# Delta rule in a hybrid decoder layer: small inverse blocks turned by VectorE in place of TensorE

## The chip, the cores and the metric
One Trainium2 chip (trn2), all 8 cores, one launch. The time is the device time of the slowest core in microseconds. Every core computes the delta rule of all heads over all 512 tokens and keeps the outputs of its own 64 tokens.

## What is computed
The layer is a LayerNorm, a mixing block (8 heads of a gated delta rule, 4 of stick-breaking attention, 4 of attention over a memory), an output projection with a LayerNorm, and a mixer that gathers for each token 128 experts' rows, `u` and `v`. Everything is float32. What matters here is the delta rule. For one head with queries, keys and values `q, k, v` and gates `g`, `beta`:

```
lower = strictly_lower(k_beta @ k.T * decay)
a_mat = lower + I
u = solve(a_mat, v_beta);  w = solve(a_mat, k_beta * exp(g))
for each chunk:
    v_new = u - w @ S
    o = (q * exp(g)) @ S + qk @ v_new
    S = S * exp(g_last) + (k * exp(g_last - g)).T @ v_new
```

## The kernel before, in words
All heads of the delta rule run in one phase, `delta_net`. It takes chunks of 128 tokens, four a head, side by side in tiles of 128x512. The triangular matrix of each chunk is inverted by doubling blocks: with `X` the inverse of the diagonal blocks of size s, those of size 2s are `X + mask(X L X)`. The kernel holds the inverse twice, `inv` and its transpose `inv_t`, as TensorE wants its stationary operand turned. `low_t` is the negated lower part, turned; `prod` (it shares the memory of `v_new`, and has that name in the profile) holds the masked product; `level_mask` holds the masks.

A head (`turn(h)` on each engine) has seven levels. Level 0 needs no product: VectorE masks `low_t` (L1505) and adds the identity (L1506). Levels 1 to 5 each do: TensorE multiplies `low_t` by `inv` into bank 2 (L1213), VectorE masks it into `prod` (L1515), TensorE multiplies `prod` by `inv_t` into bank 5 (L1221), VectorE adds it to `inv_t` (L1524). Then `inv` is made anew from `inv_t`: TensorE turns the four 128x128 chunks against the identity into bank 3 (L1230), VectorE copies bank 3 to `inv` (L1539). After level 5 only the upper left 64x64 quarters are turned (L1232, copied at L1536) and the lower right ones are copied unturned (L1534). Level 6 works on quarters (L1215, L1517, L1223, L1526). After the levels come `w_t` (L1240, copied by ScalarE), and a chain over the four chunks with the state: L1250, L1252, L1259 on TensorE, L1572, L1576, L1579 on VectorE.

TensorE's work is one order written by hand. Between its own steps stand places, `fill(n)`: each takes the next n matmuls of a stream. The stream is first the projections of heads 1 to 7 (L336, split in high and low parts, K and V; L345, plain, Q and Z; 128 places a head), then the output mix of the heads that are done (`mix`, L1161; 112 places), whose block of head 6 first waits for that head's gated output (`s_ot`). 31 places run ahead of head 0. `FILLS[h]` lists how many places stand at each step of head h; a head has 128 of them (head 6: 106, head 7: 103). At every wait of TensorE the queue stands, and with it the stream.

VectorE's work is an order by hand too. Besides the levels it does the convolutions and activations of the next head, `lower(n)` (n pieces of 128x512 that split a weight unit into its low part, L313; in head 7 two or three at each step), `norm(h - 1)` (L1467) and `apply_gate(h - 1)` (L1477 to L1480) of the head before. Between the two stands TensorE's `turn_outputs(h - 1)` (L1187), which turns the normed output of the head before. A `wait_ge` on a semaphore that VectorE itself signals keeps an instruction from reading what the one before has not yet written.

ScalarE makes the high parts of the split weights (L298) and takes projections from PSUM; GpSimd makes small powers; SyncE loads weight units of 1 MB each as their slots come free. After the delta rule follow `mix_out` (L1767, L1774), the queries (L1729) and, from about 795 us on, the gather of expert rows (L2069), which lasts to the end.

Of the kernel before, what the change touches and what calls it, by code (L numbers as in the profile page):

```python
# [26 lines left out]
P = 128  # L27
# [13 lines left out]
LEVELS = 7  # L41
PH, KEYS, TOPK = 8, 128, 16
# [80 lines left out]
FILLS = [[6] + [5] * 16 + [5] * 2 + [4] + [3, 4, 3, 4, 3, 4, 3] + [2, 2]] * (GH - 2)  # L123
FILLS += [[6] + [5] * 16 + [5] * 2 + [2] + [1] * 7 + [1, 0], [3] + [2] * 2 + [4, 5] * 7 + [4] * 2 + [4] + [3] * 7 + [0]]
# [839 lines left out]
def delta_net(core):  # L964
# [7 lines left out]
    with phase(nc) as ctx:  # L972
# [55 lines left out]
        s_x_mm, s_x, s_xt_mm, s_xt = sem("inv_mm"), sem("inv_ready"), sem("inv_t_mm"), sem("inv_t_ready")  # L1028
# [25 lines left out]
        def quarter(tile, n, half):  # L1054

            return tile[0:P // 2, n * P + half * (P // 2):n * P + (half + 1) * (P // 2)]

# [39 lines left out]
        def _(pe):  # L1097
# [91 lines left out]
            def turn(h):  # L1189
# [17 lines left out]
                for lv in range(LEVELS):  # L1207
                    if lv:
                        fill(next(places))
                        pe.wait_ge(s_x, (LEVELS - 1) * h + lv)  # L1210
# [5 lines left out]
                        mm.then_inc(s_prod_mm, 1)  # L1216
                        fill(next(places))
# [7 lines left out]
                    if lv < TOP:  # L1225
                        fill(next(places))
                        pe.wait_ge(s_xt, LEVELS * h + lv + 1)
                        for n in range(TB):
                            if lv + 1 < TOP:
                                mm = pe.transpose(chunk(bank[:, 3, :], n), chunk(inv_t, n), core.ident[:, :])  # L1230
                            else:
                                mm = pe.transpose(quarter(bank[:, 3, :], n, 0), quarter(inv_t, n, 0), core.ident[0:P // 2, 0:P // 2])  # L1232
                        mm.then_inc(s_x_mm, 1)
                    if lv == 0 and h:
                        turn_outputs(h - 1)
# [167 lines left out]
        def _(dve):  # L1403
# [87 lines left out]
            def turn(h):  # L1491
# [9 lines left out]
                for lv in range(LEVELS):  # L1501
                    if lv == 0:
# [4 lines left out]
                        lower(1 if more else 3)  # L1507
                        if h:
                            norm(h - 1)
                        dve.wait_ge(s_turned_k, h + 1)  # L1510
                        dve.tensor_tensor(blocks(k_beta[:, :]), blocks(bank[:, 6, :]), over_columns(now[:, C_BETA_EXP, :]), ALU.mult).then_inc(s_taken, 1)
                    else:
                        dve.wait_ge(s_prod_mm, (LEVELS - 1) * h + lv)
                        if lv < TOP:
                            dve.tensor_tensor(blocks(prod[:, :]), blocks(bank[:, 2, :]), over_blocks(level_mask[:, lv, :]), ALU.mult).then_inc(s_prod, 1)  # L1515
                        else:
                            dve.tensor_copy(quarters(prod, 0), quarters(bank[:, 2, :], 0)).then_inc(s_prod, 1)  # L1517
                        if not more:
# [6 lines left out]
                        else:  # L1525
                            dve.tensor_copy(quarters(inv_t, 1), quarters(bank[:, 5, :], 1)).then_inc(s_xt, 1)  # L1526
                    if not more:
# [3 lines left out]
                    if lv + 1 == TOP:  # L1531

                        dve.wait_ge(s_xt, LEVELS * h + lv + 1)
                        dve.tensor_copy(quarters(inv, 1), inv_t[P // 2:P, :].rearrange("p (b a n) -> p b a n", b=TB, a=2)[:, :, 1, :])  # L1534
                        dve.wait_ge(s_x_mm, (LEVELS - 1) * h + lv + 1)
                        dve.tensor_copy(quarters(inv, 0), quarters(bank[:, 3, :], 0)).then_inc(s_x, 1)  # L1536
                    elif lv + 1 < TOP:
                        dve.wait_ge(s_x_mm, (LEVELS - 1) * h + lv + 1)
                        dve.tensor_copy(inv[:, :], bank[:, 3, :]).then_inc(s_x, 1)  # L1539
                    if lv == 0 and h:  # L1540
                        apply_gate(h - 1)
# [629 lines left out]
```

## Time and profile before
| what | value |
|---|---|
| median of 3 runs | 1219.03 us (1216.6 to 1219.58) |
| profiled execution, its own time | 1221.57 us |
| its span, core 4, the slowest | 1219.9 us |
| spans of the 8 cores | 1196.2 to 1219.9 us |
| TensorE busy (matmuls) | 781.4 us, 64% of the span |
| VectorE busy | 803.7 us, 66% |
| DMA | 243.87 MB, mean 200 GB/s |

The profile is of one execution, on the slowest of its cores. The span runs from its first to its last instruction. Busy shares are means over stages with different limits: up to about 345 us come the embedding, the memory and attention heads, then the delta rule to about 766 us, then the experts. A start-to-start distance of two instructions on an engine is what the first one costs the queue; the durations overlap in the pipeline and are longer.

### The profile page before, as it was taken

What the parts mean: (1) busy time and instruction counts of PE and PEld (TensorE: products, weight loads), DVE (VectorE), ACT (ScalarE), POOL (GpSimd) and SP (SyncE); (2) the same over time, 40 slices, a digit from 0 to 9 for tenths busy, and PEclk for the clock granted to TensorE, in tenths of its full rate; (3) what the DMA queues carried; (4) which work ended last, traced back from release to release, by engine and by line L of the source; (5) the groups of instructions that cost most, each with busy time, mean ns of one, the idle gap of its engine ahead of it and who ended that gap; (6) DMA issues with size and microseconds to landing.
All of it is one profiled execution on the core that took longest, in us unless ns stands there. A gap on an engine that the chain in (4) does not pass through costs nothing. (4 is left out here: it accounts for less than half of the span.)

```text
span 1219.9 us, 11782 instructions; the slowest of 8 cores (1196.2 to 1219.9 us)
## 1 busy us (share of the span) xinstructions
PE 781.4 (64%) x4534; PEld 653.6 (54%) x4534; DVE 803.7 (66%) x1392; ACT 212.2 (17%) x377; POOL 361.4 (30%) x238
## 2 busy tenths in 40 slices
PE   3669999999899999999999989796000000000001
PEld 1669888886688888888888756575000000000000
DVE  6991100111456776767767698488798989989778
ACT  1444212122312121211212143111010010100000
POOL 3572333124000010100101010067636558366300
PEclk9877788899899999999999999999555555555556
DMA  7628331340431313213131499779999999999994
GB/s 240 212 92 270 139 131 42 104 138 20 145 100 54 110 44 139 81 67 113 44 138 60 159 295 341 263 254 316 335 344 335 334 345 341 339 334 339 335 341 163
DMA packets 38811, 243.87 MB, mean 200 GB/s; under 512 B 4801, under 2 KB 9185, under 8 KB 9441
## 3 DMA queue, kind: packets, MB, share of 16 engines
q0 software_dynamic: 18432, 134.23, 32.3%
q1 hardware_dynamic: 16626, 107.05, 26.3%
q10 hardware_dynamic: 3696, 1.84, 0.7%
q8 instruction: 36, 0.59, 0.2%
q14 instruction: 21, 0.17, 0.0%
HBM read 242.03 MB, written 1.06 MB: 199 GB/s over the span
## 5 line engine op out<-in xcount | busy, mean ns | idle before, releaser
L1910 PE MATMUL bank<-acc,both 128*64 128x512 f32 x8 | 5.3, 818 | 358.8 <-DVE acc L2026 358.8
L1910 PEld LDWEIGHTS bank<-acc,both 128*64 128x64 f32 x8 | 1.4, 188 | 362.0 <-issue 361.3
L336 PE MATMUL bank<-act_hi,w_hi 128*128 128x512 f32 x384 | 171.3, 446 | 2.1 <-PEq L175 2.1
L336 PE MATMUL bank<-act_lo,w_hi 128*128 128x512 f32 x384 | 164.9, 429 | 0.0
L336 PE MATMUL bank<-act_hi,w_lo 128*128 128x512 f32 x384 | 164.7, 429 | 0.0
L345 PEld LDWEIGHTS bank<-act_own,w_raw 128*128 128x128 f32 x768 | 126.2, 206 | 15.4 <-issue 1.7
L345 PE MATMUL bank<-act_own,w_raw 128*128 128x64 f32 (+1 forms) x768 | 120.5, 275 | 1.3 <-PEq L175 1.3
L1673 POOL TENSOR_TENSOR inv_norm<-sq_sum,half_neg 128x5 f32<-128x5 f32 x8 | 9.6, 1202 | 345.0 <-DVE sq_sum L1441 345.0
L305 POOL TENSOR_TENSOR w_lo<-w_raw,w_hi 128x2048 fp32r<-128x2048 f32 (+1 forms) x18 | 75.4, 4188 | 67.6 <-ACT w_hi L298 67.5
L336 PEld LDWEIGHTS bank<-act_hi,w_hi 128*128 128x128 f32 x384 | 76.9, 200 | 15.8 <-issue 6.3
L2026 DVE SCALAR_TENSOR_TENSOR acc<-w_raw,weights,acc 128x2048 f32<-128x2048 f32 x35 | 82.2, 2348 | 1.0
L336 PEld LDWEIGHTS bank<-act_lo,w_hi 128*128 128x128 f32 x384 | 76.8, 200 | 10.8 <-issue 2.0
L336 PEld LDWEIGHTS bank<-act_hi,w_lo 128*128 128x128 f32 x384 | 76.6, 200 | 11.0 <-issue 1.0
L2069 POOL DMA_INDIRECT w_raw<-in_peer_v,expert x35 | 56.2, 1606 | 44.4 <-DVE acc L2026 35.5
L298 ACT ACTIVATE w_hi<-w_raw 128x2048 fp32r<-128x2048 f32 x33 | 62.8, 1905 | 23.3 <-DMA w_raw<-in_w_mem_kv 21.4
L2010 DVE SCALAR_TENSOR_TENSOR act_lo_raw<-act_lo_raw,h 128x2048 f32<-128x2048 f32 x21 | 48.1, 2288 | 10.4 <-DMA act_lo_raw<-in_peer_u,expert 10.3
L1927 ACT ACTIVATE dots<-dots 128x4 f32<-128x4 f32 x16 | 3.3, 206 | 296.4 <-DVE w_hi_raw L2010 83.5
L893 DVE COPY att_o<-bank 64x256 f32<-64x256 f32 x4 | 1.7, 417 | 78.8 <-PE bank L770 78.8
L2026 DVE SCALAR_TENSOR_TENSOR acc<-act_hi_raw,weights,acc 128x2048 f32<-128x2048 f32 x21 | 49.3, 2348 | 0.8
L1524 DVE TENSOR_TENSOR inv_t<-inv_t,bank 128x512 f32<-128x512 f32 x40 | 27.5, 687 | 30.4 <-PE bank L1221 30.2
L336 PE MATMUL bank<-mem_hi,w_hi 128*128 128x256 f32 x128 | 39.9, 312 | 10.8 <-DVE mem_lo L628 7.0
L2069 POOL DMA_INDIRECT act_hi_raw<-in_peer_v,expert x21 | 34.9, 1661 | 36.6 <-DVE acc L2026 30.2
(351 smaller groups left out, 1876.9 us busy)
## 6 DMA issues: line engine op xcount, KB each, us to landing
w_raw<-in_w_gdn SPq DMA_DIRECT2D x32, 1024.0 KB, 9.1
w_raw<-in_w_att SPq DMA_DIRECT2D x16, 1024.0 KB, 10.8
w_raw<-in_w_out SPq DMA_DIRECT2D x12, 1024.0 KB, 10.4
w_raw<-in_w_mem_kv SPq DMA_DIRECT2D x8, 1024.0 KB, 10.5
w_raw<-in_peer_wq SPq DMA_DIRECT2D x6, 1024.0 KB, 15.7
act_lo_raw<-in_w_out SPq DMA_DIRECT2D x4, 1024.0 KB, 11.4
act_lo_raw<-in_peer_wq SPq DMA_DIRECT2D x4, 1024.0 KB, 15.8
act_hi_raw<-in_peer_wq SPq DMA_DIRECT2D x4, 1024.0 KB, 18.4
```

Of the source, the lines that this page charges most:

```text
L298: act.activation(self.parts(c)[0], self.slot(c), ACT.Copy).then_inc(self.s_hi, 1)
L305: eng.tensor_tensor(lo[:, cols], self.slot(c)[:, cols], hi[:, cols].bitcast(F32), ALU.subtract).then_inc(self.s_lo, PIECES)
L336: mm = pe.matmul(out, w, x, start=(m == 0), stop=(m == SPLIT_MM - 1))
L345: mm = pe.matmul(out, self.slot(c)[:, k * P:(k + 1) * P], x[:, k, :], start=(k == 0), stop=(k == PLAIN_MM - 1))
L893: dve.tensor_copy(o[:, :, :], O_PS).then_inc(s_o_sb, 1)
L1524: dve.tensor_tensor(inv_t[:, :], inv_t[:, :], bank[:, 5, :], ALU.add).then_inc(s_xt, 1)
L1673: pool.tensor_tensor(inv_norm[:, :], sq_sum[:, :], core.half_neg[:, :], ALU.pow).then_inc(s_inv_norm, 1)
L1910: pe.matmul(bank[0:OWN, 4 + d, :], core.both[:, 0:OWN], cols(acc, d), start=True, stop=True).then_inc(s_folded, 1)
L1927: act.activation(dots[:, here], dots[:, here], ACT.Gelu).then_inc(s_gelu, 1)
L2010: dve.scalar_tensor_tensor(out=x, in0=x, scalar=1.0, in1=h1[:, :], op0=ALU.mult, op1=ALU.mult, accum_out=dots[:, e:e + 1]).then_inc(s_dot, 1)
L2026: dve.scalar_tensor_tensor(out=acc[:, some], in0=V_PLACES[e % V_SLOTS][0][:, some], scalar=weights[:, e:e + 1], in1=acc[:, some], op0=ALU. ...
L2069: pool.indirect_dma_start(tile, None, dram[table], bass.IndirectOffsetOnAxis(ap=expert[:, e:e + 1], axis=0)).then_inc(landed[e % len(place ...
```

## The change
VectorE has an operation that turns each 32x32 square of a tile where it stands. While the inverse's blocks are no larger than 32 (after levels 0 to 4), turning each square alone turns the whole, and one such operation from `inv_t` to `inv` replaces TensorE's four transposes and VectorE's copy. After level 5 the blocks are 64, but their diagonal squares have not changed: only the square above the diagonal of the upper left quarter is turned, to its place below the diagonal; the lower right quarters are copied as before. VectorE waits for its own signal `s_xt` ahead of each. The semaphore `s_x_mm` goes, and `s_x` counts seven signals a head.

The stream's places are merged: two a level (8 and 7; in head 7, 6 and 6) where there were three (5, 5, 5; in head 7, 4 and 5 by turns), with the same sum a head. `turn_outputs(h - 1)` moves behind the first product of level 1, `apply_gate(h - 1)` behind VectorE's mask of level 1, and VectorE's transpose of level 0 stands ahead of `lower`, `norm` and `k_beta`, where the copy stood behind them.

```diff
--- before.py
+++ after.py
@@ -39,6 +39,7 @@
 TAPS = 4
 PAD = TAPS - 1
 LEVELS = 7
+SQUARE = 32
 PH, KEYS, TOPK = 8, 128, 16
 EXPERTS = KEYS * KEYS
 HALVES = P // OWN
@@ -120,8 +121,8 @@
 
 
 
-FILLS = [[6] + [5] * 16 + [5] * 2 + [4] + [3, 4, 3, 4, 3, 4, 3] + [2, 2]] * (GH - 2)
-FILLS += [[6] + [5] * 16 + [5] * 2 + [2] + [1] * 7 + [1, 0], [3] + [2] * 2 + [4, 5] * 7 + [4] * 2 + [4] + [3] * 7 + [0]]
+FILLS = [[6] + [8, 7] * 6 + [4] + [3, 4, 3, 4, 3, 4, 3] + [2, 2]] * (GH - 2)
+FILLS += [[6] + [8, 7] * 6 + [2] + [1] * 7 + [1, 0], [3] + [6, 6] * 5 + [8, 7] + [4] + [3] * 7 + [0]]
 
 SHARED, SHARE = range(2, UNITS_MEM), 1408
 
@@ -1025,7 +1026,7 @@
         s_diff, s_exp, s_exp_run, s_decay, s_decay_le = sem("log_decay"), sem("decay_exp"), sem("run_exp"), sem("decay"), sem("decay_masked")
         s_q_run, s_turned_k, s_turned_v, s_kk, s_qk = sem("q_decayed"), sem("k_turned"), sem("v_turned"), sem("kk_ready"), sem("qk_ready")
         s_low, s_prod_mm, s_prod = sem("low_ready"), sem("prod_mm"), sem("prod_ready")
-        s_x_mm, s_x, s_xt_mm, s_xt = sem("inv_mm"), sem("inv_ready"), sem("inv_t_mm"), sem("inv_t_ready")
+        s_x, s_xt_mm, s_xt = sem("inv_ready"), sem("inv_t_mm"), sem("inv_t_ready")
         s_taken, s_w_mm, s_w = sem("kv_scaled"), sem("w_mm"), sem("w_ready")
         s_v_mm, s_v, s_s_mm, s_s = sem("v_new_mm"), sem("v_new_ready"), sem("state_mm"), sem("state_ready")
         s_o_mm, s_o, s_o_sq, s_ms, s_rstd, s_on, s_o_turned, s_ot = (
@@ -1054,6 +1055,10 @@
         def quarter(tile, n, half):
 
             return tile[0:P // 2, n * P + half * (P // 2):n * P + (half + 1) * (P // 2)]
+
+        def beside(rows, i):
+
+            return rows.rearrange("p (b a n) -> p b a n", b=TB, n=SQUARE)[:, :, i, :]
 
         def quarters(tile, half):
             return tile[0:P // 2, :].rearrange("p (b a n) -> p b a n", b=TB, a=2)[:, :, half, :]
@@ -1207,13 +1212,15 @@
                 for lv in range(LEVELS):
                     if lv:
                         fill(next(places))
-                        pe.wait_ge(s_x, (LEVELS - 1) * h + lv)
+                        pe.wait_ge(s_x, LEVELS * h + lv + (lv == TOP))
                         for n in range(TB):
                             if lv < TOP:
                                 mm = pe.matmul(chunk(bank[:, 2, :], n), chunk(low_t, n), chunk(inv, n), start=True, stop=True)
                             else:
                                 mm = pe.matmul(quarter(bank[:, 2, :], n, 0), quarter(low_t, n, 1), quarter(inv, n, 0), start=True, stop=True)
                         mm.then_inc(s_prod_mm, 1)
+                        if lv == 1 and h:
+                            turn_outputs(h - 1)
                         fill(next(places))
                         pe.wait_ge(s_prod, (LEVELS - 1) * h + lv)
                         for n in range(TB):
@@ -1222,17 +1229,6 @@
                             else:
                                 mm = pe.matmul(quarter(bank[:, 5, :], n, 1), quarter(prod, n, 0), quarter(inv, n, 1), start=True, stop=True)
                         mm.then_inc(s_xt_mm, 1)
-                    if lv < TOP:
-                        fill(next(places))
-                        pe.wait_ge(s_xt, LEVELS * h + lv + 1)
-                        for n in range(TB):
-                            if lv + 1 < TOP:
-                                mm = pe.transpose(chunk(bank[:, 3, :], n), chunk(inv_t, n), core.ident[:, :])
-                            else:
-                                mm = pe.transpose(quarter(bank[:, 3, :], n, 0), quarter(inv_t, n, 0), core.ident[0:P // 2, 0:P // 2])
-                        mm.then_inc(s_x_mm, 1)
-                    if lv == 0 and h:
-                        turn_outputs(h - 1)
                 fill(next(places))
                 pe.wait_ge(s_xt, LEVELS * (h + 1))
                 pe.wait_ge(s_taken, 4 * (h + 1))
@@ -1504,17 +1500,14 @@
                         dve.wait_ge(s_low, h + 1)
                         chain.link(dve.tensor_tensor(blocks(inv_t[:, :]), blocks(low_t[:, :]), over_blocks(level_mask[:, 0, :]), ALU.mult))
                         dve.tensor_tensor(blocks(inv_t[:, :]), blocks(inv_t[:, :]), over_blocks(core.ident[:, :]), ALU.add).then_inc(s_xt, 1)
-                        lower(1 if more else 3)
-                        if h:
-                            norm(h - 1)
-                        dve.wait_ge(s_turned_k, h + 1)
-                        dve.tensor_tensor(blocks(k_beta[:, :]), blocks(bank[:, 6, :]), over_columns(now[:, C_BETA_EXP, :]), ALU.mult).then_inc(s_taken, 1)
                     else:
                         dve.wait_ge(s_prod_mm, (LEVELS - 1) * h + lv)
                         if lv < TOP:
                             dve.tensor_tensor(blocks(prod[:, :]), blocks(bank[:, 2, :]), over_blocks(level_mask[:, lv, :]), ALU.mult).then_inc(s_prod, 1)
                         else:
                             dve.tensor_copy(quarters(prod, 0), quarters(bank[:, 2, :], 0)).then_inc(s_prod, 1)
+                        if lv == 1 and h:
+                            apply_gate(h - 1)
                         if not more:
                             lower(2 if lv < TOP else 3)
                         elif lv in (1, 3, 4, 5):
@@ -1524,21 +1517,26 @@
                             dve.tensor_tensor(inv_t[:, :], inv_t[:, :], bank[:, 5, :], ALU.add).then_inc(s_xt, 1)
                         else:
                             dve.tensor_copy(quarters(inv_t, 1), quarters(bank[:, 5, :], 1)).then_inc(s_xt, 1)
+                    if lv + 1 == TOP:
+
+
+                        dve.wait_ge(s_xt, LEVELS * h + lv + 1)
+                        dve.transpose(beside(inv[SQUARE:2 * SQUARE, :], 0), beside(inv_t[0:SQUARE, :], 1)).then_inc(s_x, 1)
+                        dve.tensor_copy(quarters(inv, 1), inv_t[P // 2:P, :].rearrange("p (b a n) -> p b a n", b=TB, a=2)[:, :, 1, :]).then_inc(s_x, 1)
+                    elif lv + 1 < TOP:
+
+                        dve.wait_ge(s_xt, LEVELS * h + lv + 1)
+                        dve.transpose(inv[:, :], inv_t[:, :]).then_inc(s_x, 1)
+                    if lv == 0:
+                        lower(1 if more else 3)
+                        if h:
+                            norm(h - 1)
+                        dve.wait_ge(s_turned_k, h + 1)
+                        dve.tensor_tensor(blocks(k_beta[:, :]), blocks(bank[:, 6, :]), over_columns(now[:, C_BETA_EXP, :]), ALU.mult).then_inc(s_taken, 1)
                     if not more:
                         lower(2 if 0 < lv < TOP else 3)
                     elif lv == 3:
                         lower(1)
-                    if lv + 1 == TOP:
-
-                        dve.wait_ge(s_xt, LEVELS * h + lv + 1)
-                        dve.tensor_copy(quarters(inv, 1), inv_t[P // 2:P, :].rearrange("p (b a n) -> p b a n", b=TB, a=2)[:, :, 1, :])
-                        dve.wait_ge(s_x_mm, (LEVELS - 1) * h + lv + 1)
-                        dve.tensor_copy(quarters(inv, 0), quarters(bank[:, 3, :], 0)).then_inc(s_x, 1)
-                    elif lv + 1 < TOP:
-                        dve.wait_ge(s_x_mm, (LEVELS - 1) * h + lv + 1)
-                        dve.tensor_copy(inv[:, :], bank[:, 3, :]).then_inc(s_x, 1)
-                    if lv == 0 and h:
-                        apply_gate(h - 1)
                     if not more and 0 < lv < TOP:
                         lower(2)
                     if not more and lv in (1, 4):
```

## Rows read from the trace of the kernel before
**Rows 1.** The page's 40 slices: busy tenths of the DMA engines.
```profile
DMA  7628331340431313213131499779999999999994
```

**Rows 2.** The list of cores: span and mean granted clock.
```profile
core 4: 1219.9 us, clock 0.807
...
core 6: 1196.2 us, clock 0.833
```

**Rows 3.** L1505 on core 4: duration ns min/median/max, first and last start.
```profile
L1505 DVE TENSOR_TENSOR inv_t<-low_t,level_mask x8: 691/692/693, 349.3 to 708.8; 128x512 f32<-128x512 f32 x8
```

**Rows 4.** The same of core 6.
```profile
L1505 DVE TENSOR_TENSOR inv_t<-low_t,level_mask x8: 691/692/693, 326.1 to 685.4; 128x512 f32<-128x512 f32 x8
```

**Rows 5.** Busy time of each engine in a middle and the last head, core 4.
```profile
452.80:504.20 51.40, 50.98 (x337) 43.74 (x336) 35.55 (x80) 9.34 (x22) 3.83 (x4) 1.00 0.24 88
709.00:760.00 51.00, 45.48 (x254) 33.36 (x253) 45.90 (x85) 15.93 (x9) 0.00 (x0) 1.00 0.95 314
```

**Rows 6.** Timeline, TensorE, levels 1 to 3 of head 2 (start, us, instruction).
```profile
459.50 0.60 PE L1230 MATMUL bank<-ident,inv_t 128*128 128x128 f32 x4
459.86 0.48 PE L336 MATMUL bank<-act_hi,w_lo 128*128 128x512 f32 x1
460.17 0.39 PE L336 MATMUL bank<-act_hi,w_hi 128*128 128x512 f32 x1
460.40 0.40 PE L336 MATMUL bank<-act_lo,w_hi 128*128 128x512 f32 x1
...
465.14 0.61 PE L1230 MATMUL bank<-ident,inv_t 128*128 128x128 f32 x4
...
469.57 0.48 PE L336 MATMUL bank<-act_hi,w_lo 128*128 128x512 f32 x1
```

**Rows 7.** Timeline, TensorE, level 5 of head 2.
```profile
481.79 0.33 PE L345 MATMUL bank<-act_own,w_raw 128*128 128x64 f32 x2
482.05 0.41 PE L1232 MATMUL bank<-ident,inv_t 64*64 64x64 f32 x4
482.39 0.50 PE L336 MATMUL bank<-act_lo,w_hi 128*128 128x512 f32 x1
482.73 0.40 PE L336 MATMUL bank<-act_hi,w_lo 128*128 128x512 f32 x1
```

**Rows 8.** Timeline, TensorE, level 0 of head 3 to its first product.
```profile
504.01 0.48 PE L336 MATMUL bank<-act_hi,w_lo 128*128 128x512 f32 x1
504.50 0.66 PE L1230 MATMUL bank<-ident,inv_t 128*128 128x128 f32 x4
505.29 0.27 PE L1187 MATMUL bank<-ident,gdn_o 64*128 64x64 f32 x1
...
506.68 1.11 PE L1213 MATMUL bank<-inv,low_t 128*128 128x128 f32 x8
```

**Rows 9.** Timeline, VectorE, level 3 of head 2 and level 0 of head 3.
```profile
469.85 0.69 DVE L1524 TENSOR_TENSOR inv_t<-inv_t,bank 128x512 f32<-128x512 f32 x1 [0.74 <-PE bank L1221]
470.46 0.68 DVE L313 TENSOR_TENSOR w_lo<-w_raw,w_hi 128x512 fp32r<-128x512 f32 x1
...
503.03 0.69 DVE L1505 TENSOR_TENSOR inv_t<-low_t,level_mask 128x512 f32<-128x512 f32 x1
503.75 0.69 DVE L1506 TENSOR_TENSOR inv_t<-inv_t,ident 128x512 f32<-128x512 f32 x1
```

**Rows 10.** Groups of VectorE: xcount | busy us, mean ns of one | idle before.
```profile
L1539 DVE COPY inv<-bank 128x512 f32<-128x512 f32 x40 | 27.5, 687 | 19.9 <-PE bank L1230 19.9
...
L1536 DVE COPY inv<-bank 64x256 f32<-64x256 f32 x8 | 3.3, 416 | 2.9 <-PE bank L1232 2.9
```

**Rows 11.** Timeline, VectorE, level 0 and 1 of head 7.
```profile
715.10 0.27 DVE L1477 SCALAR_TENSOR_TENSOR y_z<-bank,gdn_norm_w,y_z 128x64 f32<-128x64 f32 x1
...
716.42 0.69 DVE L1515 TENSOR_TENSOR v_new<-bank,level_mask 128x512 f32<-128x512 f32 x1 [0.57 <-PE bank L1213]
...
718.37 0.69 DVE L1524 TENSOR_TENSOR inv_t<-inv_t,bank 128x512 f32<-128x512 f32 x1
```

## The prediction
> **What bounds the kernel now.** I read the slices first. From the 28th of 40 slices on the DMA engines are at nine tenths without a break until the last slice [rows 1]: that is the gather of expert rows, bound by transfers. The change does not touch it, so the first question is whether it moves with what stands ahead of it. The list of cores answers that: core 6 ends 23.7 us before core 4 [rows 2], and its first mask of the delta rule (L1505) starts at 326.1 us where core 4's starts at 349.3 us, 23.2 us earlier [rows 3, 4]. A core that is early in the delta rule is early by the same amount at the end. So a microsecond of the delta rule is a microsecond of the run.
>
> The same two rows give the head: L1505 comes eight times from 349.3 to 708.8 us, so a head takes 359.5 / 7 = 51.36 us. In one such stretch TensorE is busy 50.98 of 51.40 us and VectorE 35.55, at granted clock 1.00; in the stretch of the last head VectorE has 45.90 of 51.00 and TensorE 45.48, with the DMA engines at 0.95 [rows 5]. **TensorE's instruction order sets heads 0 to 6, VectorE's sets head 7.** In heads 0 to 6 each wait of TensorE is filled with places of the stream, so removed instructions shorten the head only if the places left still cover the waits.
>
> **What a turn costs TensorE.** At a middle level the turn starts at 459.50 and the next stream matmul at 459.86, which is 0.36; that matmul then takes 0.31 to the next one where the usual distance is 0.23 [rows 6]. One turn thus costs 0.36 + 0.08 = 0.44 us. A whole level is 5.64 (459.50 to 465.14), with 15 places. The two matmul groups take 0.81 each (the second ends its issue at 469.57) and each of three groups costs 0.08 behind it, so a place is (5.64 - 0.36 - 1.62 - 0.24) / 15 = 0.228.
> - Levels 1 to 4: 4 x 0.44 = 1.76 us per head.
> - Level 5, the turn of 64x64 quarters: from 481.79 to 482.39 are 0.60, of which 0.17 belong to the place before, and the matmul behind it is 0.11 slow (0.34 for 0.23) [rows 7]: 0.54, taken as 0.53.
> - Level 0: VectorE starts the last add at 503.75 [rows 9]; TensorE waits from about 504.24 to 504.50, turns, stands again until the output turn L1187 at 505.29, and starts the first product (L1213) at 506.68 [rows 8], 2.93 after that add started.
>
> **What the new transpose costs.** No row shows a VectorE transpose. From below: a 128x512 pass at twice the usual rate. A 256-column copy is 416 ns and a 512-column one 687 [rows 10], so a column is 1.06 ns and the fixed part 145; halved, 0.145 + 0.27 = 0.42 us. From above: four pieces of 128 columns, each with its fixed part, 4 x (0.145 + 0.136) = 1.12; then a pass for each of several streams, 0.145 + 2 x 0.54 = 1.23 for two and 2.32 for four. I take **0.69**: one pass over 512 columns, the price of the copy that it replaces, which handles the same number of columns on the same lanes.
>
> Before the transpose, VectorE waits for its own add. With no wait it starts the next instruction 0.61 after the last (469.85 to 470.46), with one 0.72 (503.03 to 503.75) [rows 9]: the wait costs 0.11. The Trainium skill (VectorE: DVE Perf Modes, The DRAIN you can't avoid) says that a semaphore between chained operations costs nothing extra. Here the trace differs (0.72 against 0.61), and the sum by that page would be 1197.5.
>
> **Level 0 after.** The product can start at 503.75 + 0.69 + 0.03 + 0.69 + 0.06 = 505.22, the 0.06 being TensorE's start behind VectorE's end (504.44 to 504.50 [rows 8, 9]). TensorE, with 14 places in place of 16, is there at 504.24 + 3 x 0.228 = 504.92 and waits 0.3. Against 2.93 that is 1.47. Two places (0.46) and the output turn (0.21) still have to be done later: 2.93 - 1.47 - 0.46 - 0.21 = 0.79 us.
>
> **Do the merged places cover the new wait?** Behind the second matmul group VectorE's add starts 0.28 after TensorE has gone on (469.57 to 469.85 [rows 6, 9]). The inverse is ready 0.28 + 0.69 + 0.03 + 0.69 + 0.06 = 1.75 later; eight places and the step last 8 x 0.228 + 0.08 = 1.90. Covered, by 0.15 us; a transpose over 0.84 would show as a wait at each level. The product's mask needs 0.28 + 0.69 + 0.06 = 1.03 against seven places, 1.6. VectorE's own extra work fits too: it is busy 35.55 of 51.40, and it trades one 0.69 copy for one 0.69 transpose. The output turn, moved behind level 1's first group, needs the norm: VectorE's order is transpose, one split piece, norm, which ends about 506.0, when TensorE gets there at 506.1. The gate, moved behind level 1's first mask, has the split piece and the Z activation queued behind it; TensorE's seven places (1.6) cover its 0.75 and the piece's 0.61 ahead of the next add.
>
> Per head: 0.79 + 1.76 + 0.53 = 3.08 us. Head 0 has no output turn and I count it the same. **Seven heads: 21.6 us.**
>
> **Head 7** is VectorE's. The copy leaves and the transpose comes at the same price, but each of five levels has the own wait of 0.11: +0.55. TensorE's removed turns fall into time in which it waits. The idle of 0.57 before the mask at 716.42 goes, since the product is no longer behind two batches of pieces and the gate at 715.10 [rows 11]. It comes back: the stream's place 12 of head 7 is block 14 of the output mix (8 + 8 + 4 = 20 places ahead of it in the mix, 9 of them done before head 7), and that block waits for head 6's gated output. Before, this place lay behind the second matmul group; now it lies in the six places ahead of it, while the gate (0.75 us, from 715.10 on) is moved behind the mask. So: mask at 715.2, gate done at 716.6, four places 1.0, group 0.81 + 0.28, add at 718.7 where it was 718.37. At level 5 a transpose of 32 partitions and a copy take the place of two quarter copies and of the wait for TensorE between them, which is worth some 0.35 (the turn alone held TensorE for 0.34 [rows 7]). Together head 7 loses about 0.4 + 0.55 - 0.35 = **0.6 us.** The weight transfers, the places per head (128 before and after), ScalarE and GpSimd keep their order and move along; I cost them at nothing, and their cover is the same TensorE stretch.
>
> **Sum:** 21.6 - 0.6 = 21.0 us. The profiled execution, 1221.57 with a span of 1219.9, becomes 1200.6; it lay 2.5 above the median of the runs, 1219.03, which becomes **1198.0**.
>
> **Rivals.**
> 1. *The transpose is dearer, 1.12 to 1.23 us.* With price T the loss is 28 x (T - 0.84) for the four covered levels of seven heads and 12 x (T - 0.69) for level 0 and head 7. T = 1.12 gives 7.8 + 5.2 = 13.0: **1211.0**. T = 1.23 gives 10.9 + 6.5 = 17.4: 1215.4, no difference that can be told. For it: nothing in the trace shows how VectorE turns four-byte data. Against: every one-stream form follows 145 + 1.06 per column. The Trainium skill (VectorE: DVE Perf Modes, The three transpose paths) has 311 ns for 128x128 in bf16; four times that is 1.24, an estimate that would give 1215.8. Chance 0.13.
> 2. *The other side: the transpose is slower than TensorE's turn and copy together.* The sum turns at 21.0 = 28 x (T - 0.84) + 12 x (T - 0.69), T = 1.32. Four streams, 2.32, would cost 41.4 + 19.6 = 61.0: **1258**. The place is TensorE's wait before L1213 in every level. For it only that four-byte squares may be moved a byte at a time. Chance 0.06.
> 3. *The steps around the turns don't come back,* the 0.08 to 0.11 behind each and small slips in cover: 7 x (4 x 0.08 + 0.2) = 3.6 back, **1201.6**. Chance 0.08.
> 4. *Head 6's gain is eaten by transfers* of the output weights (0.95 busy in the last stretch): 3.1 back, 1201.1. Against: no DMA releases TensorE there now, and every load starts when TensorE frees a slot. Chance 0.03.
> 5. *It doesn't do what it says:* the gather does not start earlier, 1219. The two cores speak against it. Chance 0.02.
>
> **How the numbers follow.** The forecast has 0.68. Range: below, a transpose of 0.42 gives 12 x 0.27 = 3.2, and 28 turns at 0.05 more 1.4: 1193.5. Above, to rival 1 at 1.12 and 2 us more for its own uncertainty, 1213. Left out are the dearest transposes and rival 5, under 2 in 10. A measurement tells 0.3% (3.7 us) from nothing. Faster: forecast, rivals 3 and 4 and half of rival 1, 0.85; the same: the other half and rival 5, 0.09; slower 0.06.
>
> **What would show it.** A transpose group of 40 with a mean near 690 ns; L1230 and L1232 gone; 48.3 us from head to head; no wait before L1213 in levels 2 to 5 and some 0.3 at level 1; one wait of TensorE of about 1 us in head 7 in the mix; the gather starting some 21 us earlier. I am wrong if the transpose is over 0.84, if TensorE waits at every level, or if the heads shorten and the end does not.

## The result and the profile after
The changed kernel took 1203.78 us (median of 4 runs, 1202.15 to 1204.24) against 1219.3 us: a ratio of 0.9875, 95% interval 0.9849 to 0.99, so 15.5 us faster. The forecast was 1198.0, with a range of 1193.5 to 1213, so the time lies inside the range and the gain is 15.5 of the 21.0 us forecast. One of the four executions, 1204.24, had one die at a lower clock than the other, and the ratio leaves it out.

The spans of the cores scatter by 20 to 30 us, because the phases ahead of the delta rule end at different times on each core. What the change does shows more sharply inside each core, from the first level mask of the delta rule to the end of the span. This stretch has a median over the eight cores of 869.8 us before (867.0 to 870.7) and 853.0 after (850.0 to 853.8): 16.8 us less. I use it, and its three parts, for all kernels below: the head (first to last level mask, divided by seven), the last head (last mask to the start of the last matmul of `mix_out`), and the rest.

| kernel | head | last head | rest (median) | mask to end (median) |
|---|---|---|---|---|
| before | 51.35 | 60.6 | 449.8 | 869.8 |
| changed | 48.70 | 61.7 to 62.6 | 450.2 | 853.0 |

Heads give 7 x 2.65 = 18.6 us, the last head takes 1.1 or more back, and the rest does not move by more than it scatters (447 to 451).

Inside a head the gain is spread unevenly. Distances from the first matmul of one level's product to that of the next, core 4, heads 1 to 5 (they agree within 0.05):

| kernel | level 1 | level 2 | level 3 | level 4 | level 5 | level 6 and the next level 0 |
|---|---|---|---|---|---|---|
| before | 5.74 | 5.64 | 5.60 | 5.61 | 5.82 | 22.93 |
| changed | 5.74 | 5.18 | 5.22 | 5.23 | 5.38 | 21.95 |

VectorE's groups of the changed kernel, shapes kept apart (core 4, mean ns of one, then idle ahead):

```profile
L1529 DVE STREAM_TRANSPOSE inv<-inv_t 128x512 f32<-128x512 f32 x40 | 28.5, 712 | 1.4
L1517 DVE TENSOR_TENSOR inv_t<-inv_t,bank 128x512 f32<-128x512 f32 x40 | 27.5, 687 | 46.1 <-PE bank L1228 46.0
L1524 DVE STREAM_TRANSPOSE inv<-inv_t 32x128 f32<-32x128 f32 x8 | 2.4, 301 | 0.3
```

The unknown price is 0.712 us for 128x512, against the 0.69 I had taken from [rows 10]. With the 301 ns of 128 columns, on 32 partitions, it comes to 1.07 ns a column and 164 ns fixed, if the number of partitions does not matter, which no run here tells apart. That is one pass. The idle of VectorE ahead of L1517, the add to `inv_t`, is 46.1 us where it was 30.4 (L1524 before); VectorE waits for TensorE in the heads, as before.

The timeline of TensorE in head 3 (core 4), where [rows 6 to 8] answer to it:

```profile
492.06 0.48 PE L337 MATMUL bank<-act_lo,w_hi 128*128 128x512 f32 x1
492.60 1.16 PE L1218 MATMUL bank<-inv,low_t 128*128 128x128 f32 x8
493.69 0.27 PE L1192 MATMUL bank<-ident,gdn_o 64*128 64x64 f32 x1
493.89 0.50 PE L337 MATMUL bank<-act_hi,w_lo 128*128 128x512 f32 x1
...
498.34 1.05 PE L1218 MATMUL bank<-inv,low_t 128*128 128x128 f32 x8
...
502.80 0.48 PE L337 MATMUL bank<-act_lo,w_hi 128*128 128x512 f32 x1
503.12 0.39 PE L337 MATMUL bank<-act_hi,w_lo 128*128 128x512 f32 x1
...
503.52 1.11 PE L1218 MATMUL bank<-inv,low_t 128*128 128x128 f32 x8
...
508.73 1.11 PE L1218 MATMUL bank<-inv,low_t 128*128 128x128 f32 x8
```

The product of level 1 starts 0.54 behind the place ahead of it. That place, a matmul marked 0.48, follows a small one (L346) and costs 0.31 to 0.32, as others of its kind in this stretch do (502.80 to 503.12 is one), and not the mean 0.23. So TensorE waits 0.22 there, where I had said 0.3. Levels 2 and 3 take 5.18 and 5.21 us from product to product, with no gap ahead of the product; [rows 6] had 5.64 from turn to turn. But level 1, from 492.60 to 498.34, takes 5.74, as long as before, when it still held a turn. The same place in head 3 of the kernel before, behind the product of level 1 at 506.68 [rows 8]:

```profile
507.55 0.48 PE L336 MATMUL bank<-act_hi,w_hi 128*128 128x512 f32 x1
...
512.42 1.05 PE L1213 MATMUL bank<-inv,low_t 128*128 128x128 f32 x8
```

From group to stream it was 0.87, and is now 1.29, because the output turn (L1192) stands between. Head 0 has no output turn, and there level 1 did get shorter, from 5.80 to 5.34.

VectorE at the same place:

```profile
491.10 0.69 DVE L1502 TENSOR_TENSOR inv_t<-inv_t,ident 128x512 f32<-128x512 f32 x1
491.83 0.71 DVE L1529 STREAM_TRANSPOSE inv<-inv_t 128x512 f32<-128x512 f32 x1
492.46 0.65 DVE L314 TENSOR_TENSOR w_lo<-w_raw,w_hi 128x512 fp32r<-128x512 f32 x1
```

The transpose starts 0.73 behind the add that it waits for, and the next instruction 0.63 behind the transpose. The inverse is ready at 492.54, and TensorE goes on at 492.60.

Head 7, VectorE, where [rows 11] answers to it:

```profile
692.02 0.67 DVE L1506 TENSOR_TENSOR v_new<-bank,level_mask 128x512 f32<-128x512 f32 x1
692.62 0.27 DVE L1473 SCALAR_TENSOR_TENSOR y_z<-bank,gdn_norm_w,y_z 128x64 f32<-128x64 f32 x1
...
695.56 0.69 DVE L1517 TENSOR_TENSOR inv_t<-inv_t,bank 128x512 f32<-128x512 f32 x1 [0.98 <-PE bank L1228]
...
701.22 0.68 DVE L1506 TENSOR_TENSOR v_new<-bank,level_mask 128x512 f32<-128x512 f32 x1
...
703.78 0.69 DVE L1517 TENSOR_TENSOR inv_t<-inv_t,bank 128x512 f32<-128x512 f32 x1 [0.68 <-PE bank L1228]
```

The first idle, 0.98 ahead of level 1's add, was forecast from the mix block that waits for the gate. The second, 0.68 at level 2, was not. TensorE's timeline there and the granted clock in stretches of 5 and of 2.5 us show where it comes from:

```profile
693.43 0.50 PE L1166 MATMUL bank<-act_hi,o_parts 128*128 128x512 f32 x1 [1.76 <-DVE o_parts L1476]
...
694.47 1.06 PE L1228 MATMUL bank<-inv_t,v_new 128*128 128x128 f32 x8
...
698.98 0.39 PE L1166 MATMUL bank<-act_hi,o_parts 128*128 128x512 f32 x1
699.21 0.40 PE L1166 MATMUL bank<-w_lo_in_place,o_parts 128*128 128x512 f32 x1
701.96 1.78 PE L1228 MATMUL bank<-inv_t,v_new 128*128 128x128 f32 x8 [2.35 <-DVE v_new L1506]
703.39 0.77 PE L1166 MATMUL bank<-act_hi,o_parts 128*128 128x512 f32 x1
703.97 0.63 PE L1166 MATMUL bank<-w_lo_in_place,o_parts 128*128 128x512 f32 x1
```

```profile
695.00:700.00 5.00, 4.47 (x25) 3.25 (x23) 4.40 (x8) 2.87 (x2) 0.00 (x0) 1.00 1.01 292
700.00:705.00 5.00, 3.04 (x12) 2.75 (x13) 4.29 (x8) 0.69 (x1) 0.00 (x0) 0.73 1.05 320
705.00:710.00 5.00, 4.99 (x29) 4.07 (x28) 4.95 (x10) 3.46 (x2) 0.00 (x0) 0.93 0.99 328
...
703.10:705.60 2.50, 2.50 (x8) 2.09 (x8) 1.79 (x3) 0.06 (x1) 0.00 (x0) 0.50 0.92 295
```

Behind the second of two waits, 1.76 and 2.35 us, the same matmul takes 0.63 where it took 0.40, and the group 1.78 where level 1's took 1.06. The granted clock is at its lower level, 1.2 GHz, in the 2.5 us from 703.1 (0.50), and the 5 us around have a mean of 0.73. The group's extra 0.72 accounts for the idle of 0.68. On three cores the clock falls there, on four behind the first wait, the gate's, and on core 1 behind both, which makes its last head 62.6 us. In the kernel before head 7's longest wait was 1.4 us until its levels were done, and the clock stayed at 1.00 on all cores. The Trainium skill (TensorE: Matmul & The Clock Gate, Why this matters for your kernels) warns that idle gaps between matmul bursts bring the clock down; the trace agrees, with gaps of 1.76 and 2.35 us.

### The profile page after: what moved, and what is told of

It is laid out like the page before. It is cut to its first block and busy times, and to the rows that moved or that the text cites. A ratio compares the mean times of both kernels' runs of the same rounds, so it can differ in the third digit from the quotient of the medians.

```text
span 1200.4 us, 11398 instructions; the slowest of 8 cores (1170.7 to 1200.4 us)
## 1 busy us (share of the span) xinstructions
PE 760.1 (63%) x4342; PEld 634.6 (53%) x4342; DVE 796.8 (66%) x1392; ACT 211.9 (18%) x377; POOL 357.8 (30%) x238
## 3 DMA queue, kind: packets, MB, share of 16 engines
HBM read 242.03 MB, written 1.06 MB: 203 GB/s over the span
## 5 line engine op out<-in xcount | busy, mean ns | idle before, releaser
L346 PEld LDWEIGHTS bank<-act_own,w_raw 128*128 128x128 f32 x768 | 128.1, 206 | 17.2 <-issue 1.7
L346 PE MATMUL bank<-act_own,w_raw 128*128 128x64 f32 (+1 forms) x768 | 120.6, 276 | 1.3 <-PEq L176 1.3
L2067 POOL DMA_INDIRECT w_raw<-in_peer_v,expert x35 | 52.3, 1494 | 53.1 <-DVE acc L2024 44.6
L1517 DVE TENSOR_TENSOR inv_t<-inv_t,bank 128x512 f32<-128x512 f32 x40 | 27.5, 688 | 45.9 <-PE bank L1228 45.7
L1228 PEld LDWEIGHTS bank<-inv_t,v_new 128*128 128x128 f32 x320 | 42.0, 193 | 7.7 <-DVE v_new L1506 5.4
```

What stands on the lines that cost most here:

```text
L346: mm = pe.matmul(out, self.slot(c)[:, k * P:(k + 1) * P], x[:, k, :], start=(k == 0), stop=(k == PLAIN_MM - 1))
L1228: mm = pe.matmul(chunk(bank[:, 5, :], n), chunk(prod, n), chunk(inv_t, n), start=True, stop=True)
L1517: dve.tensor_tensor(inv_t[:, :], inv_t[:, :], bank[:, 5, :], ALU.add).then_inc(s_xt, 1)
L2067: pool.indirect_dma_start(tile, None, dram[table], bass.IndirectOffsetOnAxis(ap=expert[:, e:e + 1], axis=0)).then_inc(landed[e % len(place ...
```

## The experiments
Times below are in microseconds. Where one value is given, all eight cores have it within 0.05 (head) or 0.1 (last head). The chips of these runs had the kernel before at 1205 us, so whole times are not to be set against the 1203.78 above. The profiled executions took, in the order below, 1211.6, 1202.7, 1252.6, 1182.3, 1185.2, 1189.0, 1187.8 and 1184.4 us. They are single executions, whose whole times scatter by several microseconds, so the stretches carry the argument.

**The transpose twice.** (The first copy overwrites a tile that is free; nothing is left out.)

```diff
+                        chain.mark(dve.transpose(prod[:, :], inv_t[:, :]))
                         dve.transpose(inv[:, :], inv_t[:, :]).then_inc(s_x, 1)
+                        chain.wait()
```

> Each full transpose of VectorE is issued twice, the first time into the tile of the masked product, which is free then; only the second signals. The inverse is then ready 0.63 us later at five levels. My theory (the places cover 1.90 us, of which the single transpose leaves 0.16): TensorE waits 0.63 - 0.16 = 0.47 more at levels 2 to 5 and 0.63 at level 1, so a head goes from 48.70 to about 51.2 us, and the last head, VectorE's, gains 5 x 0.63 = 3.1 (61.8 to 64.9): 21 us in all, slower than the kernel with one transpose by that and about as slow as the kernel before, 1221 to 1225. Rival (much more of a transpose's price is hidden than I think): the head stays under 49.5. Rival (VectorE bounds the heads too): a head gains 5 x 0.63 = 3.15 and becomes 51.85.

Measured: head 51.49, last head 64.8 to 65.8, mask to end 875.8 (median). VectorE's groups and TensorE's waits in the heads, core 4:

```profile
L1529 DVE STREAM_TRANSPOSE v_new<-inv_t 128x512 f32<-128x512 f32 x40 | 28.5, 711 | 1.4
L1530 DVE STREAM_TRANSPOSE inv<-inv_t 128x512 f32<-128x512 f32 x40 | 26.8, 669 | 0.0
```

```profile
PE bank L1218 <- DVE inv L1530: 13.6, 35, 0.7
```

The second copy adds 2.79 to a head where I expected 2.5, and 3.3 to the last head by medians (3.1 expected). TensorE now waits at all 35 products. In all it is 22.8 us for 0.63 us of transpose: a transpose of 1.34 us leaves the kernel 6 us slower than before. (The 1221 to 1225 that I expected stood on the other chip's level; here it is 1211.6 against 1205.3 before.) The turning point is lower than the 1.32 that I worked out: 875.8 less 869.8, at 22.8 / 0.63 = 36 us per microsecond, puts it near 1.17, an estimate. The formula of rivals 1 and 2 gives 21.6 for the step from 0.71 to 1.34, so its slope was right within 6%; their premise, the dear transpose, was wrong.

**Fewer places ahead of the product.**

```diff
-FILLS = [[6] + [8, 7] * 6 + [4] + ...
+FILLS = [[6] + [8, 7] + [6, 9] * 4 + [8, 7] + [4] + ...
```

> In heads 0 to 6, levels 2 to 5 have 6 places ahead of the product and 9 behind it in place of 8 and 7; the sum is the same. My theory: TensorE is there 0.46 us earlier, of which 0.16 were slack, so it waits 0.30 at each of four levels, and the group behind a wait is 0.05 to 0.10 dearer: a head of 50.0 to 50.3 us in place of 48.70, 9 to 11 us in all. Rival (the place of the stream between the two steps does not matter while the sum is the same, since VectorE has slack): 48.7 to 48.9.

Measured: head 50.33, last head 61.5 to 62.7. TensorE, core 4, level 2:

```profile
487.78 0.39 PE L337 MATMUL bank<-act_hi,w_lo 128*128 128x512 f32 x1
488.32 1.16 PE L1218 MATMUL bank<-inv,low_t 128*128 128x128 f32 x8 [0.15 <-DVE inv L1529]
489.24 0.48 PE L337 MATMUL bank<-act_hi,w_hi 128*128 128x512 f32 x1
```

The gap is 0.54 behind a place of 0.23, and the group costs 0.92 where it costs 0.81 with no wait ahead. A head is 1.63 longer for four levels, 0.41 at each: about 0.30 of missing cover, and 0.11 that the wait adds at the group. The head is a little longer than the 50.0 to 50.3 expected. The sum of the places is not what counts; where they stand does.

**The merged places alone, TensorE still turns.** This is the kernel before with other fills.

```diff
-FILLS = [[6] + [5] * 16 + [5] * 2 + [4] + ...
+FILLS = [[6] + [0] + [8, 7, 0] * 5 + [8, 7] + [4] + ...
```

> The kernel before, TensorE's transposes and VectorE's copies kept, with the merged places alone: 8 ahead of a product, 7 behind it, none ahead of a transpose (head 7: 6, 6, 0). My theory: the transpose now waits for VectorE's add with nothing to cover it, about 0.95 us at five levels and 1.2 at level 0, so a head goes from 51.36 to 57 us and the whole gets 35 to 42 us slower. Rival (a good part of the gain comes from fewer switches between the stream and the groups, not from the removed transposes): a head of 51.0 us or less.

Measured: head 57.4 to 57.9, last head 62.9 to 64.5, mask to end 916.1, which is 46 us slower than before. TensorE's waits on core 4:

```profile
PE bank L1230 <- DVE inv_t L1524: 21.9, 28, 0.8
PE bank L1230 <- DVE inv_t L1506: 7.9, 7, 1.2
PE bank L1232 <- DVE inv_t L1524: 5.5, 7, 0.8
```

Each turn now waits 0.8 (1.1 at level 0), with nothing ahead of it. The loss is larger than the 35 to 42 expected, and a head longer than the 57 expected. The waits for the turns are 35.3 us in seven heads, 5.0 a head; without them a head would still be some 52.5, an estimate, and not below 51.35. So fewer switches between stream and groups bring no gain that shows here; the merging becomes possible because TensorE has one wait less a level.

**The ninth place at level 0.**

```diff
-FILLS = [[6] + [8, 7] * 6 + [4] + ...
+FILLS = [[6] + [9, 7] + [8, 7] * 4 + [8, 6] + [4] + ...
```

> Nine places in place of eight ahead of level 1's product in heads 0 to 6, and six in place of seven at level 6. My theory: TensorE waited there 0.3 us for the transpose, which a place of 0.23 now fills: a head of 48.47 us in place of 48.70, 1.6 us in all. Rival (the wait shown is the time of filling the pipe after any such switch, not a wait): 48.70.

Measured: head 48.44 to 48.47 (last head 61.5 to 63.6, with the clock at 0.93 or 0.86 in its first 25 us). TensorE, core 4:

```profile
473.23 0.40 PE L337 MATMUL bank<-act_hi,w_lo 128*128 128x512 f32 x1
473.46 1.15 PE L1218 MATMUL bank<-inv,low_t 128*128 128x128 f32 x8
```

The group now follows its place by 0.23, the place's own cost. So the gap was a wait, no longer than one place, and the place fills it.

**The output turn in that wait.**

```diff
                         fill(next(places))
+                        if lv == 1 and h:
+                            turn_outputs(h - 1)
                         pe.wait_ge(s_x, ...)
```

Its later place behind the group goes, and `norm(h - 1)` stands between level 0's add and transpose.

> The output turn of the head before stands ahead of level 1's product, in TensorE's wait for the inverse, and VectorE's norm, which it needs, stands between the last add and the transpose of level 0. My theory (of the 0.42 us a head by which my sum missed, the output turn between the group and the stream has 0.2 to 0.3): a head of 48.35 to 48.45 us in place of 48.70, the inverse of level 0 being 0.07 later. Rival (the miss lies in the merged fills and not at the output turn): 48.70 or, with the norm in the way of the transpose, 48.8 to 48.9.

Measured: head 48.40 to 48.43, last head 61.1 with the clock at 1.00 on all cores. TensorE, core 4:

```profile
472.36 0.48 PE L337 MATMUL bank<-act_lo,w_hi 128*128 128x512 f32 x1
472.77 0.27 PE L1192 MATMUL bank<-ident,gdn_o 64*128 64x64 f32 x1
472.97 1.16 PE L1220 MATMUL bank<-inv,low_t 128*128 128x128 f32 x8
473.88 0.48 PE L337 MATMUL bank<-act_hi,w_lo 128*128 128x512 f32 x1
```

From group to stream it is now 0.91 (472.97 to 473.88) where it was 1.29 with the output turn between. So that turn cost 0.38 there, where I had counted 0.21. The head without one says the same: in the changed kernel level 1 of head 0 takes 5.34 and that of the others 5.74, 0.40 more.

**The gate's place in head 7.**

```diff
-[3] + [6, 6] * 5 + [8, 7] + [4] + ...
+[3] + [6, 2, 10, 6] + [6, 6] * 3 + [8, 7] + [4] + ...
```

> Only in head 7: the six places ahead of level 1's second group become two and the six behind it ten, so that the mix block that waits for head 6's gated output lies behind the group, as before the change. My theory: TensorE's wait of 1.8 us for the gate goes, VectorE's idle of 0.98 ahead of its add goes, and with the gap the granted clock stays at 1.00 through head 7, so that the idle of 0.68 at level 2 goes too: the last head is 60.1 to 60.8 us in place of 61.8. Rival: the clock falls because of the later wait of 2.35 us for level 2's mask, which the edit leaves in: the clock still shows 0.93 and the last head is 60.8 to 61.3. Rival: head 7 is bound by VectorE's order whatever TensorE does there: 61.7.

Measured: last head 60.5 on six cores and 61.0 on one, with a clock of 0.93 in its first 25 us, and 60.2 on the one core that stayed at 1.00. Both theories had a part. The gate's wait was worth 1.2, which is the gain that the first expected. But the clock still fell on seven cores behind the wait of 2.35 to 2.37 us, as the rival said (in the changed kernel five of the nine falls lay behind the gate's wait, and those are gone). The fall costs 0.3 here, 0.8 on one core.

**A piece between add and transpose, head 7.**

```diff
                     elif lv + 1 < TOP:
+                        if not more and lv:
+                            lower(1)
                         dve.wait_ge(s_xt, ...)
                         dve.transpose(inv[:, :], inv_t[:, :]).then_inc(s_x, 1)
```

(one piece less behind it)

> Only in head 7, levels 1 to 4: one of the two split pieces behind the transpose is moved ahead of it, between VectorE's add and the transpose that waits for that add. The same instructions, one behind the other. My theory (the wait for the own add costs VectorE 0.11 us each, since with a piece between the add is long done): the last head gets 4 x 0.11 = 0.4 us shorter, 61.3 to 61.4 us in place of 61.7 to 61.8. Rival (a semaphore between two chained operations costs nothing): 61.7. Rival (the inverse is now later by 0.5 us and TensorE's chain bounds the head): 62 or more.

Measured: last head 60.7 on five cores with the clock at 1.00, and 61.5 to 61.9 on three at 0.93. VectorE, core 4, level 2:

```profile
691.57 0.69 DVE L1517 TENSOR_TENSOR inv_t<-inv_t,bank 128x512 f32<-128x512 f32 x1
692.18 0.69 DVE L314 TENSOR_TENSOR act_lo<-act_lo_raw,act_hi 128x512 fp32r<-128x512 f32 x1
692.78 0.70 DVE L1530 STREAM_TRANSPOSE inv<-inv_t 128x512 f32<-128x512 f32 x1
693.41 0.65 DVE L314 TENSOR_TENSOR act_lo<-act_lo_raw,act_hi 128x512 fp32r<-128x512 f32 x1
```

The distances are 0.61, 0.60 and 0.63; the 0.11 of the own wait is gone. The 61.3 to 61.4 that I expected was met on no core, since the clock held on five of them, which I had not expected. The clean comparison is with the next kernel, which is the changed one with the clock held: 61.2 against 60.7, so 0.5 for four waits (0.4 expected).

**TensorE kept busy in head 7.** Four matmuls more, whose product is not used.

```diff
+            def keep_busy(n):
+                for _ in range(n):
+                    pe.matmul(bank[:, 3, :], core.ones[:, :], low_t[:, :], start=True, stop=True)
...
+                        if lv == 1 and not more:
+                            keep_busy(2)
                         fill(next(places))
+                        if lv == 2 and not more:
+                            keep_busy(2)
```

> The changed kernel with four more matmuls of 128x512 in head 7, about a microsecond each, whose product nobody reads: two ahead of the places in which TensorE waits 1.8 us for head 6's gated output, two ahead of its wait of 2.35 us for level 2's mask. My theory (the fall of the granted clock in head 7 follows TensorE's idle time there): the clock shows 1.00 on all cores, and the last head is 61.1 us in place of 61.7 to 62.6, though TensorE does more. Rival (the clock falls for another reason, such as the traffic of all cores): still 0.93 or 0.86, and the last head as long as before or longer.

Measured: clock 1.00 on all eight cores, last head 61.2 (61.3 on one core). The same stretch on core 4 as above:

```profile
681.00:686.00 5.00, 4.87 (x24) 3.52 (x24) 4.83 (x8) 2.87 (x2) 0.00 (x0) 1.00 0.89 313
686.00:691.00 5.00, 4.21 (x24) 2.79 (x23) 4.92 (x10) 1.55 (x2) 0.00 (x0) 1.00 0.96 288
```

More work on TensorE makes the last head 0.5 to 1.4 shorter. In both profiled executions of the changed kernel the clock fell on all eight cores, and with the gaps filled it fell on none, at a DMA share on core 4 of 0.89 and 0.96 against 1.01 and 1.05. So the idle time has a part in the fall, and dense traffic alone does not bring it down.

What in the gaps decides is open, for the length of the longest wait does not. The kernel with the output turn moved kept its clock on all cores with waits of 1.65 and 2.36 us, and the kernel with the merged places alone lost it on six cores with no wait over 1.34. Core 4 of the first and core 0 of the second:

```profile
672.27 0.50 PE L1166 MATMUL bank<-act_hi,o_parts 128*128 128x512 f32 x1 [1.65 <-DVE o_parts L1476]
...
680.80 1.16 PE L1228 MATMUL bank<-inv_t,v_new 128*128 128x128 f32 x8 [2.36 <-DVE v_new L1506]
```

```profile
741.55 1.16 PE L1221 MATMUL bank<-inv_t,v_new 128*128 128x128 f32 x8 [1.18 <-DVE v_new L1515]
743.48 0.72 PE L1230 MATMUL bank<-ident,inv_t 128*128 128x128 f32 x4 [0.78 <-DVE inv_t L1524]
...
744.43 0.63 PE L1161 MATMUL bank<-w_lo_in_place,o_parts 128*128 128x512 f32 x1
```

**Four edits together** (the ninth place, the output turn, the gate's place and the piece between; not the matmuls that keep TensorE busy), measured twice, the second time beside the changed kernel itself.

> The four edits together: gate's place in head 7, piece between add and transpose in head 7, ninth place at level 0, output turn in the wait. My theory: the wait at level 1 can be filled only once, by the place or by the turn, so a head is 48.15 to 48.3 us and the last head 60.0 to 60.4: 3.0 to 3.9 us from the heads and 1.4 to 1.7 from the last against the changed kernel, some 5 us in all, and about 21 to 22 us (0.982) under the kernel before. Rival (they add up in full): a head of 48.1 us. Rival (head 7's gains are taken back by transfers behind it): the stretch behind the last head, 450 us before, grows by the gain.

Measured: head 48.36 to 48.39, last head 59.5 to 59.6, clock 1.00 on all cores; 1183.92 us, ratio to before 0.9826 (0.9811 to 0.9842). The heads fall a little short of the expected 48.15 to 48.3: the ninth place adds only 0.03 to the output turn. The last head is shorter than the 60.0 to 60.4 expected, with the clock held on all cores.

> The changed kernel once more, on the chip and in the call of the next kernel, so that the two can be set against each other and against the kernel before. My theory: the first measurement (0.9875, interval 0.9849 to 0.99) was 15.5 us where the stretch from the delta rule to the end is 16.8 us shorter core by core; the median here is 0.985 to 0.988 of the kernel before. Rival (the gain is 21 us, and the first comparison was low by chance): 0.982 to 0.984.

> The four edits together once more. My theory, from their trace (heads 0.32 us shorter each, the last head 2.2 us, 4.4 us in all): 0.3 to 0.45% under the changed kernel of the same call, 0.982 to 0.984 of the kernel before. Rival (the stretch behind takes the gain back): no difference from the changed kernel.

Measured side by side: changed kernel 1186.23 us, 0.9852 (0.9835 to 0.9869); four edits 1182.51 us, 0.9817 (0.9803 to 0.9831); before 1204.95. The four edits are 3.7 us, 0.3%, under the changed kernel by medians (medians of mask to end: 846.9 against 852.3), and the two intervals do not overlap, if narrowly. The changed kernel's second ratio, 18.7 us, lies on the other side of the 16.8 us of the core-by-core stretch than the first, 15.5; both intervals hold 16.8, and neither holds the 21.0 forecast.

## Why the prediction held, and where its sizes were off
- **TensorE's order bounds heads 0 to 6: right.** Doubling the transpose showed in TensorE's waits, and moved places moved the head, both by about the amounts of the cover arithmetic.
- **The transpose at 0.69: right,** 0.71, one pass. Rivals 1 and 2 fell with it. (By its own sum rival 2's time is 1259, not 1258.)
- **The cover of 0.15: right** (0.14 left with the real price). The level 0 wait of 0.3 measured 0.22. The forecast had TensorE arrive at 504.24, one mean place of 0.23 behind 504.01; that place is of the kind that costs 0.31, and with 504.32 its own sum gives 0.22.
- **"Per head: 0.79 + 1.76 + 0.53 = 3.08 us": too large, 2.65.** Two sizes in it were off. The first is the output turn, which moved behind level 1's group and was counted with its issue alone, 0.21. Group and turn cost 0.44 more there than the group alone did (1.09 to L1192 and 0.20 against 0.87, and 0.02 more behind). Of this 0.38 is the turn and the rest the wait ahead of the group. It took back the whole of the removed transpose, and level 1 did not get shorter at all. The second is the price of the turns, which was read at one place: levels 2 to 4 gained 0.46, 0.38 and 0.38 in place of 0.44 each, and level 5 0.44 in place of 0.53. Level 1 makes 0.23 of the missing 0.43, levels 2 to 4 make 0.10 and level 5 makes 0.09. The third rival, that the steps do not all come back, had part of the truth.
- **Head 7 at +0.6: its terms were right, and one was missing,** +1.1 to +2.0. With the clock held the last head is 61.2 against 60.6 before, the forecast 0.6. The gate's place is worth 1.0 there (61.2 against 60.2, the core that kept its clock); less the idle of 0.57 that goes, this is the 0.4 of the forecast. Four own waits are 0.5. That leaves -0.3 for level 5 (-0.35 forecast), which was not measured by itself. The step that was missing is what TensorE's gaps do to its clock, 0.5 to 1.4 here. The forecast had one wait of about 1 us; there were two, of 1.76 and 2.35.
- **The gather moves one for one: right.** The rest is 449.8 before and 450.2 after, no difference that can be told, so rival 5 fell; rival 4 too, as no load held TensorE.
- **The sum:** 21.6 was 18.6, the 0.6 was 1.1 to 2.0, which makes 16.6 to 17.5 for the forecast 21.0; the median of the stretches is 16.8. Both misses lie on the same side, and the range held them because it had been left wide for a dearer transpose.

What stays open is what in TensorE's idle time decides whether the clock falls.

## What to carry to other kernels
Moving an operation to another engine pays here through the wait it removes from the queue that bounds the stage; count the removed instruction and the step around it, then place the freed filler where the remaining waits are, since with the same sum, moved places cost 1.63 a head here. Price a moved instruction by its neighbours at the new place, not by its own issue time. And look for gaps that a reordering opens on TensorE where another engine sets the pace: they can cost a second time through the clock, and a matmul that nobody needs was cheaper here than the gap.

## What was not expected of the hardware
- A VectorE transpose of float32 squares runs at 1.07 ns a column, as a copy does: 712 ns for 128x512, 301 for 32x128 (the copies: 687 ns for 512 columns, 416 for 256). The Trainium skill (VectorE: DVE Perf Modes, The three transpose paths) has 311 ns for 128x128 in bf16; the 301 for 128 columns of float32 lies near it. Multiplying the 311 by four for 512 columns, which gave my 1.24, does not fit the 0.71, as it counts the fixed part four times.
- Behind a gap of TensorE of 1.76 or 2.35 us in head 7 the granted clock fell to 1.2 GHz, on every core behind one or the other or both; four matmuls in the gaps kept it at 2.4 GHz on all. Yet with gaps of 1.65 and 2.36 us it held on all cores, and in another kernel it fell on six with none over 1.34.
- A semaphore wait on VectorE's own last instruction costs 0.11 us (0.72 against 0.61 from start to start), and an independent instruction between the two hides it.
